# A hybrid recurrent layer on eight cores: VectorE forms the delta rule's first inverse estimate in four operations from PSUM, without GpSimd's product of decay and row scalars

## The chip, the cores and the metric

The kernel runs on the 8 cores of one Trainium2 chip. Each core has TensorE (PE; PEld are its weight loads), VectorE (DVE), ScalarE (ACT), GpSimd (POOL) and SyncE (SP, which only issues transfers), an SBUF of 128 partitions and eight PSUM banks of 128x512 float32. GpSimd doesn't reach PSUM here: all of its operands lie in SBUF. The metric is the device time in microseconds (us) of the slowest core; shorter is better. Every core runs the same program on its own data (one of 8 new sequences and 16 of the 128 sample sequences), and no core waits for another.

## What is computed

The layer normalises its input, projects it and runs two branches: an RG-LRU, which is a linear recurrence for each channel, and a gated delta rule with 8 heads of 128x128 state. The part that matters here is the delta rule in chunks (the kernel takes chunks of 128 tokens, the reference of 64; the result is the same):

```python
def gated_delta_rule_chunked(q, k, v, g, beta, S0):
    ...
    gc = jnp.cumsum(chunks(g), axis=-1)
    diff = gc[..., :, None] - gc[..., None, :]
    decay = jnp.where(causal, jnp.exp(jnp.where(causal, diff, 0.0)), 0.0)
    kb = kc * bc[..., None]
    M = jnp.where(strict, jnp.einsum('nbhik,nbhjk->nbhij', kb, kc) * decay, 0.0)
    P = -M
    Tinv = jnp.broadcast_to(jnp.eye(C, dtype=M.dtype), M.shape)
    for _ in range((C - 1).bit_length()):
        Tinv = Tinv + jnp.einsum('nbhij,nbhjk->nbhik', Tinv, P)
        P = jnp.einsum('nbhij,nbhjk->nbhik', P, P)
    u = jnp.einsum('nbhij,nbhjv->nbhiv', Tinv, vc * bc[..., None])
    w = jnp.einsum('nbhij,nbhjk->nbhik', Tinv, kb * jnp.exp(gc)[..., None])
    a_qk = jnp.where(causal, jnp.einsum('nbhik,nbhjk->nbhij', qc, kc) * decay, 0.0)
    ...
```

The triangle that is inverted is I + M. M takes the products of the keys, a scalar for each row (beta and the norm of the key) and the decay. The kernel needs -M, transposed where it suits the matmuls, as the start of a Newton iteration for the inverse.

## The kernel before, in words

**Setup and norm** (0 to about 110 us): the input is normalised, transposed into `xn`, and row sums of the decays are formed. **The loop** (about 110 to 925 us): 36 steps `t` (`NSLOT`). Work comes in 34 *units* `q`: 32 of them are a head and a quarter of the prompt (four chunks of 128 tokens, so tiles of 128 x 4 x 128), units 16 and 33 (`SQ`) carry four heads of the sample sequences each. **State and merge** (to the end): the last sample heads, the branch projections and the output projection.

The order of every engine's work is written out by hand: `pe_program`, `act_program`, `dve_program`, `pool_program` and `sp_program` are lists of calls for each step, each with the unit that it works on (`t`, `t - 1`, `t - 2`, and `lru(t)` = t + 3 for the RG-LRU's units). Each engine goes through its list in order and waits at semaphores (`wait_ge`). So a late operation holds up all that stands behind it on its engine.

What happens to one unit `q` in step t = q, around the change:
- GpSimd subtracts (`pool_dsub`, L2206) and masks (`pool_dmsk`, L2213) the decays' exponents into `dd`; ScalarE's `act_dex` (L1312) takes the exponential into `gI`, float32.
- VectorE's `dve_rk` (L1729 to L1737) makes the row scalars `nbr` (128x4) from the key norms, and right behind it runs the RG-LRU's scan `dve_lsc` (L1925).
- GpSimd's `pool_gB` (L2224) multiplies `gI` with `nbr`, each scalar repeated along 128 elements, into `gB`, 128x512 float32.
- TensorE's `pe_pk` (L743) puts keys times keys and keys times queries into banks 4 and 5 (`ps[2]`), VectorE's `dve_aqk` (L1772) multiplies the latter with `gI`, and `dve_p0` (L1761) the former with `gB` into `p0`, bfloat16. Both banks are free once `p0_ok` is up.
- GpSimd's `pool_y1` (L2233) puts ones on the diagonal of `p0`: the first estimate `yT` of the inverse. TensorE transposes it (`pe_nT`, L756) and VectorE adds -2I (`dve_nA`, L1782).
- Then six rounds improve the estimate (two for a sample unit): TensorE `pe_a` (L770), VectorE `dve_r` (L1788), TensorE `pe_b` (L779), ScalarE `act_e` (L1318). Round 1 lies in step q, rounds 2 to 6 in step q + 1, between the work for other units.

GpSimd's queue in a step, from where it matters: `pool_lig` (L2282), in steps that begin a head the weight transfers `pool_gw` and `pool_lw` (L2105, L2116, L2117: six issues), in some steps `pool_vnm` (L2265), then **`pool_gB`** (L2224), in some steps `pool_se` (L2274), `pool_lout` (L2343, which writes `lo` from the scan's result and the gate `lsg`), `pool_cast` (one transfer), `pool_qt` (L2177), `pool_lbx` (L2299), `pool_y1` (L2233), and then the next step's `pool_dsub`. ScalarE's next gate `act_lsg` (L1488) must wait until `lo` has read the last one, and TensorE's projection `pe_l0` (L647) takes the PSUM bank that `act_lsg` frees.

VectorE's queue there: `dve_rk`, `dve_lsc`, `dve_vn` (L1794), `dve_ev` (L1748), `dve_r` round 5, `dve_s32` (L1806), a tap of a convolution (`dve_conv`, L1687), `dve_aqk`, **`dve_p0`**, a tap, `dve_r` round 6, a tap, `dve_nA`, `dve_ot` (L1823), the LRU's taps (L1884) with `dve_r` round 1 between them, `dve_vn`, `dve_r` round 2.

There is one buffer each of `gI`, `gB` and `p0`, three of `nbr`. Late in the kernel, `pool_tail` uses `gB`'s memory for something else (`half`), before and after the change. The state update of the last sample heads (`dve_tail_new`, L1975) is a row of four operations for each of four tiles; it stands outside the loop.

Of the kernel before, what the change touches and what calls it, by code (L numbers as in the profile page):

```python
# [9 lines left out]
ALU = mybir.AluOpType  # L10
# [123 lines left out]
class Kernel:  # L134
# [213 lines left out]
    def signals(self):  # L348
# [36 lines left out]
        self.sqk_ok, self.ssk_ok, self.t1_ok, self.nk_ok, self.nbr_ok = (sig(n, U) for n in ("sqk_ok", "ssk_ok", "t1_ok", "nk_ok", "nbr_ok"))  # L385
        self.kt_ok, self.k16_ok, self.vt_ok, self.v2_ok = (sig(n, U) for n in ("kt_ok", "k16_ok", "vt_ok", "v2_ok"))
        self.kg_ok, self.kd_ok, self.qt_ok, self.sqq_ok = (sig(n, U) for n in ("kg_ok", "kd_ok", "qt_ok", "sqq_ok"))
        self.dd_ok, self.gI_ok, self.gB_ok = (sig(n, U) for n in ("dd_ok", "gI_ok", "gB_ok"))
        self.pk_ok, self.p0_ok, self.aqk_ok, self.y1_ok = (sig(n, U) for n in ("pk_ok", "p0_ok", "aqk_ok", "y1_ok"))
        self.p_last = self.p0_ok  # L390
        self.nT_ok, self.nA_ok = sig("nT_ok", U), sig("nA_ok", U)
# [912 lines left out]
    def act_dex(self, e, q):  # L1304
        if not unit(q):
            return
        n = len(self.gI)
        if q >= n:
            e.wait_ge(self.gB_ok.s, self.gB_ok[q - n])
            e.wait_ge(self.aqk_ok.s, self.aqk_ok[q - n])  # L1310
        e.wait_ge(self.dd_ok.s, self.dd_ok[q])
        e.activation(out=self.gI[q % n][:], in_=self.dd[q % len(self.dd)][:], func=AF.Exp).then_inc(*self.gI_ok.up(q))  # L1312
# [408 lines left out]
    def dve_rk(self, e, q):  # L1721
        if not unit(q):
            return
        t, n = self.dve_step, len(self.t1)
        if q >= n:
            e.wait_ge(self.nk_ok.s, self.nk_ok[q - n])
        e.wait_ge(self.ssk_ok.s, self.ssk_ok[q])
        t1, rr = self.t1[q % n], self.rr[0]
        e.tensor_scalar(out=t1[:], in0=self.bank(2)[:, 0:4], scalar1=EPS, scalar2=None, op0=ALU.add).then_inc(*self.t1_ok.up(q))  # L1729
        e.wait_ge(self.t1_ok.s, self.t1_ok[q])  # L1730
        v = t.of(e.reciprocal(out=rr[:], in_=t1[:]))
        if q not in SQ:
            b = back(q, len(self.nbr))
            if b is not None:
                e.wait_ge(self.gB_ok.s, self.gB_ok[b])
        e.wait_ge(t.s, v)
        e.tensor_tensor(out=self.pick(self.nbr, self.nbrS, q)[:].unsqueeze(2), in0=rr[:].unsqueeze(2), in1=self.tok(self.nbeta, q),  # L1737
                        op=ALU.mult).then_inc(*self.nbr_ok.up(q))
# [13 lines left out]
    def dve_p0(self, e, q):  # L1752
        if not unit(q):
            return
        n = len(self.p0)
        if q >= n:
            e.wait_ge(self.y1_ok.s, self.y1_ok[q - n])
        e.wait_ge(self.pk_ok.s, self.pk_ok[q])
        e.wait_ge(self.gB_ok.s, self.gB_ok[q])
        pk = self.ps[2][:].rearrange("p (c a t) -> p c a t", a=2, t=128)[:, :, 0, :]  # L1760
        e.tensor_tensor(out=self.p0[q % n][:], in0=pk, in1=self.gB[q % len(self.gB)][:], op=ALU.mult).then_inc(*self.p0_ok.up(q))  # L1761

    def dve_aqk(self, e, q):
        if not unit(q):
# [249 lines left out]
    def pool_program(self, e):  # L2014
# [3 lines left out]
        for t in range(NSLOT):  # L2018
# [15 lines left out]
            self.pool_gw(e, t - 2)  # L2034
            self.pool_lw(e, lru(t - 1))
            self.pool_vnm(e, t - 4, 1)
            self.pool_gB(e, t)
            self.pool_se(e, t - 2, 1)
            self.pool_se(e, t - 3, 3)
            self.pool_lout(e, lru(t - 2))  # L2040
# [167 lines left out]
    def pool_dmsk(self, e, q):  # L2208
# [2 lines left out]
        d, m = self.dd[q % len(self.dd)][:], (self.maskn_b if q in SQ else self.maskn)[:].unsqueeze(1).broadcast_to([128, 4, 128])  # L2211
        e.wait_ge(self.pool_step.s, self.dd_at)
        e.tensor_tensor(out=d, in0=d, in1=m, op=ALU.add).then_inc(*self.dd_ok.up(q))  # L2213

    def pool_gB(self, e, q):
        if not unit(q):
            return
        n = len(self.gB)
        if q >= n:
            e.wait_ge(self.p0_ok.s, self.p0_ok[q - n])  # L2220
        e.wait_ge(self.gI_ok.s, self.gI_ok[q])
        e.wait_ge(self.nbr_ok.s, self.nbr_ok[q])
        nb = self.pick(self.nbr, self.nbrS, q)[:].unsqueeze(2).broadcast_to([128, 4, 128])
        e.tensor_tensor(out=self.gB[q % n][:], in0=self.gI[q % len(self.gI)][:], in1=nb, op=ALU.mult).then_inc(*self.gB_ok.up(q))  # L2224

    def pool_y1(self, e, q):
        if not unit(q):
# [417 lines left out]
```

## Time and profile before

| What | us |
|---|---|
| Time before, median of 3 runs | 1302.22 (1298.31 to 1327.6) |
| The profiled execution, its time | 1303.95 |
| Its span, slowest core (core 0) | 1302.3 |
| Spans of the eight cores | 1302.3, 1293.6, 1287.4, 1296.1, 1297.9, 1281.1, 1295.4, 1288.7 |
| Mean granted TensorE clock of the cores | 0.936 to 0.947 |

The span goes from the first to the last instruction of a core; the time holds a little more around it. The profile gives every instruction its start, its duration and its line, and lists for idle time which operation ended it. A clock of 1.00 is the higher of TensorE's two levels (2.4 GHz) granted all the time. All rows below are of core 0. A step is numbered by its unit: step 8 is the one in which unit 8's `p0` is formed.

### The profile page before, as it was taken

What the parts mean: (1) busy time and instruction counts of PE and PEld (TensorE: products, weight loads), DVE (VectorE), ACT (ScalarE), POOL (GpSimd) and SP (SyncE); (2) the same over time, 40 slices, a digit from 0 to 9 for tenths busy, and PEclk for the clock granted to TensorE, in tenths of its full rate; (3) what the DMA queues carried; (4) which work ended last, traced back from release to release, by engine and by line L of the source; (5) the groups of instructions that cost most, each with busy time, mean ns of one, the idle gap of its engine ahead of it and who ended that gap; (6) DMA issues with size and microseconds to landing.
All of it is one profiled execution on the core that took longest, in us unless ns stands there. A gap on an engine that the chain in (4) does not pass through costs nothing.

```text
span 1302.3 us, 28660 instructions; the slowest of 8 cores (1281.1 to 1302.3 us)
## 1 busy us (share of the span) xinstructions
PE 1043.4 (80%) x7379; PEld 595.6 (46%) x7379; DVE 875.4 (67%) x1814; ACT 848.0 (65%) x1618; POOL 760.3 (58%) x945
## 2 busy tenths in 40 slices
PE   2664778888788777878878877876589999999994
PEld 2342445444445444444545444444246544445572
DVE  3653899999999977889888998997324522222221
ACT  3653889888888787777878787877331234444463
POOL 3233687877868787787887887776323223223332
PEclk9767999999999889999999999988688999999997
DMA  9702162362542442353463161353895431213221
GB/s 201 189 5 46 29 95 53 57 89 38 79 69 44 77 99 47 76 91 70 83 112 81 34 121 42 70 111 55 176 307 162 129 122 56 95 62 97 98 89 74
DMA packets 90188, 118.17 MB, mean 91 GB/s; under 512 B 8521, under 2 KB 62921, under 8 KB 88754
## 3 DMA queue, kind: packets, MB, share of 16 engines
q1 hardware_dynamic: 78002, 92.71, 26.8%
q0 software_dynamic: 12032, 23.63, 14.3%
q8 instruction: 69, 1.13, 0.4%
q14 instruction: 85, 0.70, 0.2%
HBM read 112.16 MB, written 38.27 MB: 116 GB/s over the span
## 4 chain that ended last, share of the span: by engine, by line
PE 46%; issue 15%; DVE 13%; ACT 11%; POOL 8%; DMA 5%; POOLq 1%; DVEq 0%; ACTq 0%; SPq 0%
PE ps L953 18%; PE ps L613 5%; PE ps L1070 4%; PE ps L620 4%; DVE s_cv L1687 4%; DMA s_Er<-row_scratch 2%; DVE s_rw L1788 2%; DMA s_xt<-xp 2%; ACT s_yT L1318 2%; PE ps L770 2%; ACT L1358 2%; PE ps L779 2%; PE ps L993 1%; ACT s_rs L1358 1%; ACT s_cv L1194 1%
## 5 line engine op out<-in xcount | busy, mean ns | idle before, releaser
L1687 DVE SCALAR_TENSOR_TENSOR s_cv<-ps,s_vecs,s_cv 128x509 f32<-128x509 f32 (+2 forms) x288 | 212.8, 739 | 20.5 <-ACT s_cv L1194 17.8
L613 PE MATMUL ps<-s_xn,s_gw 128*128 128x512 bf16 x512 | 142.9, 404 | 38.0 <-DVE s_zc L1693 21.3
L1788 DVE TENSOR_TENSOR s_rw<-ps,s_p2I 128x512 bf16<-128x512 f32 x196 | 134.0, 683 | 34.4 <-PE ps L770 33.8
L1318 ACT CAST s_yT<-ps 128x512 bf16<-128x512 f32 x192 | 111.8, 582 | 59.5 <-PE ps L779 58.7
L620 PE MATMUL ps<-s_xn,s_gw 128*128 128x512 bf16 x512 | 140.5, 399 | 1.7 <-ACT s_wT L1334 1.3
L2003 DVE SCALAR_TENSOR_TENSOR s_ms<-s_ms,ps 128x512 f32<-128x512 f32 (+2 forms) x80 | 47.5, 606 | 94.6 <-PE ps L953 79.0
L2388 POOL TENSOR_TENSOR s_yt<-s_yt,s_xr 128x1024 f32<-128x1024 f32 x17 | 40.1, 2356 | 112.9 <-DVE s_yt L2010 112.9
L770 PE MATMUL ps<-s_nA,s_yT 128*128 128x128 bf16 x768 | 75.7, 222 | 32.3 <-ACT s_yT L1318 29.4
L1519 ACT ACTIVATE s_ms<-ps 128x512 f32<-128x512 f32 (+2 forms) x80 | 40.0, 533 | 92.5 <-PE ps L953 72.3
L2010 DVE SCALAR_TENSOR_TENSOR s_yt<-s_yt,s_ssD,s_npb 128x1024 f32<-128x1024 f32 x17 | 22.6, 1328 | 112.3 <-ACT s_ssD L1138 112.3
L2375 POOL TENSOR_TENSOR s_mgd<-s_ms 128x512 bf16<-128x512 f32 (+2 forms) x40 | 44.0, 1105 | 91.9 <-DVE s_ms L2003 91.9
L1194 ACT ACTIVATE s_cv<-ps,s_vecs 128x509 f32<-128x509 f32 (+1 forms) x96 | 65.8, 687 | 45.2 <-PE ps L620 44.7
L779 PE MATMUL ps<-s_yT,s_rw 128*128 128x128 bf16 x768 | 77.2, 225 | 11.1 <-DVE s_rw L1788 10.7
L770 PEld LDWEIGHTS ps<-s_nA,s_yT 128*128 128x128 bf16 x768 | 53.8, 99 | 70.5 <-issue 48.0
L647 PE MATMUL ps<-s_xn,s_lw 128*128 128x512 bf16 x256 | 69.8, 397 | 15.3 <-ACT s_lsg L1488 14.7
L613 PEld LDWEIGHTS ps<-s_xn,s_gw 128*128 128x128 bf16 x512 | 45.0, 102 | 80.2 <-issue 51.0
L1530 ACT COPY s_yt<-ps 128x512 f32<-128x512 f32 x34 | 19.8, 586 | 83.8 <-PE ps L1070 83.8
L1884 DVE SCALAR_TENSOR_TENSOR s_xc<-ps,s_vecs,s_xc 128x509 f32<-128x509 f32 (+2 forms) x96 | 71.3, 742 | 3.6
L2186 POOL TENSOR_TENSOR s_kg<-s_k,s_egc 128x512 bf16<-128x512 bf16 x34 | 35.7, 1050 | 60.5 <-ACT s_k L1302 60.5
L654 PE MATMUL ps<-s_xn,s_lw 128*128 128x512 bf16 x256 | 69.1, 394 | 0.0
L620 PEld LDWEIGHTS ps<-s_xn,s_gw 128*128 128x128 bf16 x512 | 48.1, 102 | 45.4 <-issue 11.8
L779 PEld LDWEIGHTS ps<-s_yT,s_rw 128*128 128x128 bf16 x768 | 53.5, 100 | 28.9 <-issue 23.3
(344 smaller groups left out, 3022.3 us busy)
## 6 DMA issues: line engine op xcount, KB each, us to landing
s_Gr<-row_scratch SPq DMA_DIRECT2D x34, 256.0 KB, 3.7
s_Er<-row_scratch SPq DMA_DIRECT2D x34, 256.0 KB, 6.0
s_xt<-xp SPq DMA_DIRECT2D x16, 512.0 KB, 10.8
s_gw<-winr POOLq DMA_DIRECT2D x32, 256.0 KB, 7.8
s_xr<-xp SPq DMA_DIRECT2D x16, 512.0 KB, 4.2
yp<-s_yt SPq DMA_DIRECT2D x16, 512.0 KB, 2.9
s_s<-sgS SPq DMA_DIRECT2D x24, 256.0 KB, 6.6
o_sgs<-s_s SPq DMA_DIRECT2D x24, 256.0 KB, 4.5
```

The costliest lines, as they stand in the source:

```text
L613: e.matmul(self.bank(b), lhsT=self.gw[h % 2][j][:, k, :], rhs=self.xn[:, k, s * 512:s * 512 + 512], start=(k == 0), stop=False)
L620: ins = e.matmul(self.bank(self.z_bank[(j, q)]), lhsT=self.gw[h % 2][j][:, k, :], rhs=self.xn[:, k, s * 512:s * 512 + 512], start=False, s ...
L647: e.matmul(self.bank(b), lhsT=self.lw[g % 2][j][:, k, :], rhs=self.xn[:, k, s * 512:s * 512 + 512], start=(k == 0), stop=False)
L654: ins = e.matmul(self.bank(self.z_bank[("l%d" % j, r)]), lhsT=self.lw[g % 2][j][:, k, :], rhs=self.xn[:, k, s * 512:s * 512 + 512], start= ...
L770: ins = e.matmul(self.bank(3)[:, c * 128:(c + 1) * 128], lhsT=y[:, c, :], rhs=nA[:, c, :], start=True, stop=True)
L779: ins = e.matmul(self.bank(3)[:, c * 128:(c + 1) * 128], lhsT=self.rw[0][:, c, :], rhs=y[:, c, :], start=True, stop=True)
L953: ins = e.matmul(self.bank(self.bank_of[(s, c, j)])[:, 0:n], lhsT=self.mw[c][:, j, k, :], rhs=x, start=(k == 0), stop=(k == KC - 1))
L1194: e.activation(out=self.cv[j][0][:, a:512], in_=self.bank(self.z_bank[(j, q)])[:, a:512], func=AF.Identity, scale=self.vecs[:, blk:blk + 1 ...
L1318: e.copy(out=self.pick(self.yT, self.yTS, q)[:], in_=self.bank(3).rearrange(G3, t=128)).then_inc(*self.y_ok.up((q, k)))
L1687: ins = e.scalar_tensor_tensor(out=out[:, sh:512], in0=z[:, 0:512 - sh], scalar=w, in1=out[:, sh:512], op0=ALU.mult, op1=ALU.add)
L1788: e.tensor_tensor(out=self.rw[0][:], in0=self.bank(3).rearrange(G3, t=128), in1=self.p2I[:].unsqueeze(1).broadcast_to([128, 4, 128]), op=A ...
L1884: ins = e.scalar_tensor_tensor(out=xc[:, sh:512], in0=z[:, 0:512 - sh], scalar=wc(i), in1=xc[:, sh:512], op0=ALU.mult, op1=ALU.add)
```

## The change

`dve_p0` no longer reads `gB`. It takes the keys' product from PSUM, multiplies it with the row scalar `nbr` and with the decay `gI` in one `scalar_tensor_tensor` for each of the four chunks, as a scalar operand is one number for each partition and so one chunk's. `pool_gB` and its semaphore are gone; who waited for `gB_ok` (the next `act_dex`, the write of `nbr` three units on) waits for `p0_ok`.

```diff
--- before.py
+++ after.py
@@ -385,7 +385,7 @@
         self.sqk_ok, self.ssk_ok, self.t1_ok, self.nk_ok, self.nbr_ok = (sig(n, U) for n in ("sqk_ok", "ssk_ok", "t1_ok", "nk_ok", "nbr_ok"))
         self.kt_ok, self.k16_ok, self.vt_ok, self.v2_ok = (sig(n, U) for n in ("kt_ok", "k16_ok", "vt_ok", "v2_ok"))
         self.kg_ok, self.kd_ok, self.qt_ok, self.sqq_ok = (sig(n, U) for n in ("kg_ok", "kd_ok", "qt_ok", "sqq_ok"))
-        self.dd_ok, self.gI_ok, self.gB_ok = (sig(n, U) for n in ("dd_ok", "gI_ok", "gB_ok"))
+        self.dd_ok, self.gI_ok = (sig(n, U) for n in ("dd_ok", "gI_ok"))
         self.pk_ok, self.p0_ok, self.aqk_ok, self.y1_ok = (sig(n, U) for n in ("pk_ok", "p0_ok", "aqk_ok", "y1_ok"))
         self.p_last = self.p0_ok
         self.nT_ok, self.nA_ok = sig("nT_ok", U), sig("nA_ok", U)
@@ -1306,7 +1306,7 @@
             return
         n = len(self.gI)
         if q >= n:
-            e.wait_ge(self.gB_ok.s, self.gB_ok[q - n])
+            e.wait_ge(self.p0_ok.s, self.p0_ok[q - n])
             e.wait_ge(self.aqk_ok.s, self.aqk_ok[q - n])
         e.wait_ge(self.dd_ok.s, self.dd_ok[q])
         e.activation(out=self.gI[q % n][:], in_=self.dd[q % len(self.dd)][:], func=AF.Exp).then_inc(*self.gI_ok.up(q))
@@ -1732,7 +1732,7 @@
         if q not in SQ:
             b = back(q, len(self.nbr))
             if b is not None:
-                e.wait_ge(self.gB_ok.s, self.gB_ok[b])
+                e.wait_ge(self.p0_ok.s, self.p0_ok[b])
         e.wait_ge(t.s, v)
         e.tensor_tensor(out=self.pick(self.nbr, self.nbrS, q)[:].unsqueeze(2), in0=rr[:].unsqueeze(2), in1=self.tok(self.nbeta, q),
                         op=ALU.mult).then_inc(*self.nbr_ok.up(q))
@@ -1756,9 +1756,14 @@
         if q >= n:
             e.wait_ge(self.y1_ok.s, self.y1_ok[q - n])
         e.wait_ge(self.pk_ok.s, self.pk_ok[q])
-        e.wait_ge(self.gB_ok.s, self.gB_ok[q])
-        pk = self.ps[2][:].rearrange("p (c a t) -> p c a t", a=2, t=128)[:, :, 0, :]
-        e.tensor_tensor(out=self.p0[q % n][:], in0=pk, in1=self.gB[q % len(self.gB)][:], op=ALU.mult).then_inc(*self.p0_ok.up(q))
+        e.wait_ge(self.gI_ok.s, self.gI_ok[q])
+        e.wait_ge(self.nbr_ok.s, self.nbr_ok[q])
+        pk = self.ps[2][:].rearrange("p (c a t) -> p c a t", a=2, t=128)
+        nb, g = self.pick(self.nbr, self.nbrS, q), self.gI[q % len(self.gI)]
+        for c in range(4):
+            ins = e.scalar_tensor_tensor(out=self.p0[q % n][:, c, :], in0=pk[:, c, 0, :], scalar=nb[:, c:c + 1], in1=g[:, c, :],
+                                         op0=ALU.mult, op1=ALU.mult)
+        ins.then_inc(*self.p0_ok.up(q))
 
     def dve_aqk(self, e, q):
         if not unit(q):
@@ -2034,7 +2039,6 @@
             self.pool_gw(e, t - 2)
             self.pool_lw(e, lru(t - 1))
             self.pool_vnm(e, t - 4, 1)
-            self.pool_gB(e, t)
             self.pool_se(e, t - 2, 1)
             self.pool_se(e, t - 3, 3)
             self.pool_lout(e, lru(t - 2))
@@ -2211,17 +2215,6 @@
         d, m = self.dd[q % len(self.dd)][:], (self.maskn_b if q in SQ else self.maskn)[:].unsqueeze(1).broadcast_to([128, 4, 128])
         e.wait_ge(self.pool_step.s, self.dd_at)
         e.tensor_tensor(out=d, in0=d, in1=m, op=ALU.add).then_inc(*self.dd_ok.up(q))
-
-    def pool_gB(self, e, q):
-        if not unit(q):
-            return
-        n = len(self.gB)
-        if q >= n:
-            e.wait_ge(self.p0_ok.s, self.p0_ok[q - n])
-        e.wait_ge(self.gI_ok.s, self.gI_ok[q])
-        e.wait_ge(self.nbr_ok.s, self.nbr_ok[q])
-        nb = self.pick(self.nbr, self.nbrS, q)[:].unsqueeze(2).broadcast_to([128, 4, 128])
-        e.tensor_tensor(out=self.gB[q % n][:], in0=self.gI[q % len(self.gI)][:], in1=nb, op=ALU.mult).then_inc(*self.gB_ok.up(q))
 
     def pool_y1(self, e, q):
         if not unit(q):
```

## Rows read from the trace of the kernel before

**Rows 1.** The page, part 1: busy us (share of the span) and instructions.
```profile
PE 1043.4 (80%) x7379; PEld 595.6 (46%) x7379; DVE 875.4 (67%) x1814; ACT 848.0 (65%) x1618; POOL 760.3 (58%) x945
```

**Rows 2.** Windows of core 0: us, each engine's busy us, clock, DMA share, GB/s.
```profile
110.00:435.00 325.00, 258.88 (x2070) 148.02 (x2071) 293.11 (x630) 267.80 (x510) 242.20 (x329) 0.97 0.38 60
435.00:903.00 468.00, 371.64 (x2928) 218.27 (x2925) 408.70 (x856) 367.04 (x726) 370.35 (x470) 0.96 0.41 78
```

**Rows 3.** Waits, whole run: us in total, times, longest us.
```profile
DVE s_rw L1788 <- PE ps L770: 33.8, 70, 2.1
...
DVE s_nA L1782 <- PE ps L756: 20.6, 23, 10.2
...
ACT s_lsg L1488 <- POOL s_lo L2343: 19.7, 23, 2.5
...
PE ps L756 <- POOL s_yT L2233: 17.5, 24, 1.9
```

**Rows 4.** The chain of waits, 134 to 903 us: shares by line; pieces: start us, us.
```profile
by line: issue 23.1%; PE ps L613 7.2%; PE ps L620 6.5%; DVE s_cv L1687 5.5%; DVE s_rw L1788 3.4%; ACT L1358 2.7%; ACT s_yT L1318 2.7%; PE ps L770 2.6%; PE ps L779 2.4%; POOL s_gB L2224 1.5%; PE ps L654 1.5%; ACT s_rs L1358 1.4%; POOL s_lo L
...
231.09 1.27 POOL s_gB L2224
...
594.02 0.67 DVE s_p L1761
...
897.66 1.14 POOL s_gB L2224
```

**Rows 5.** Groups of GpSimd by line: shapes xcount | busy us, mean ns | idle before.
```profile
L2224 POOL TENSOR_TENSOR s_gB<-s_gI,s_nbr 128x512 f32<-128x512 f32 x32 | 55.2, 1726 | 19.6 <-DVE s_nbr L1737 19.6
```

**Rows 6.** Timeline, step 8: start us, us, operation, [idle before <-releaser].
```profile
300.17 1.72 DVE L1925 TENSOR_TENSOR_SCAN s_lh<-s_la,s_lh,s_lb 128x512 f32<-128x512 f32 x1
...
300.79 1.94 POOL L2224 TENSOR_TENSOR s_gB<-s_gI,s_nbr 128x512 f32<-128x512 f32 x1
...
302.69 1.27 POOL L2343 TENSOR_TENSOR s_lo<-s_lh,s_lsg 128x512 bf16<-128x512 f32 x1
...
304.10 0.60 ACT L1488 ACTIVATE s_lsg<-ps 128x512 f32<-128x512 f32 x1 [0.68 <-POOL s_lo L2343]
...
304.76 0.67 DVE L1761 TENSOR_TENSOR s_p<-ps,s_gB 128x512 bf16<-128x512 f32 x1
...
305.36 0.73 DVE L1687 SCALAR_TENSOR_TENSOR s_cv<-ps,s_vecs,s_cv 128x510 f32<-128x510 f32 x1
...
306.39 0.69 DVE L1788 TENSOR_TENSOR s_rw<-ps,s_p2I 128x512 bf16<-128x512 f32 x1 [0.30 <-PE ps L770]
...
306.88 0.64 POOL L2233 TENSOR_SCALAR_AFFINE_SELECT s_yT<-s_p 128x512 bf16<-128x512 bf16 x1
...
308.15 0.69 DVE L1782 TENSOR_TENSOR s_nA<-ps,s_m2I 128x512 bf16<-128x512 f32 x1 [0.34 <-PE ps L756]
```

**Rows 7.** Timeline, step 6, which loads weights.
```profile
256.29 1.10 POOL L2224 TENSOR_TENSOR s_gB<-s_gI,s_nbr 128x512 f32<-128x512 f32 x1
...
258.89 0.60 ACT L1488 ACTIVATE s_lsg<-ps 128x512 f32<-128x512 f32 x1 [1.54 <-POOL s_lo L2343]
...
261.09 0.69 DVE L1788 TENSOR_TENSOR s_rw<-ps,s_p2I 128x512 bf16<-128x512 f32 x1 [1.10 <-PE ps L770]
```

**Rows 8.** Instructions of three lines: ns min/median/max, first and last start us.
```profile
L1975 DVE SCALAR_TENSOR_TENSOR s_s<-s_s,s_eglS,ps x32: 339/342/348, 973.5 to 994.1; 128x128 f32<-128x128 f32 x32
...
L1687 DVE SCALAR_TENSOR_TENSOR s_cv<-ps,s_vecs,s_cv x288: 729/739/751, 111.7 to 905.6; 128x509 f32<-128x509 f32 x48, 128x511 f32<-128x511 f32 x48, 128x510 f32<-128x510 f32 x48
...
L1713 DVE SCALAR_TENSOR_TENSOR s_cvS<-s_zpS,s_vecs,s_cvS x72: 334/640/1441, 132.7 to 896.2; 128x128 f32<-128x128 f32 x72
```

**Rows 9.** Timeline of VectorE: eight state updates in a row.
```profile
978.77 2.16 DVE L1975 SCALAR_TENSOR_TENSOR s_s<-s_s,s_eglS,ps 128x128 f32<-128x128 f32 x8 [3.10 <-PE ps L1028]
```

**Rows 10.** Timeline of VectorE, step 9.
```profile
331.29 0.69 DVE L1782 TENSOR_TENSOR s_nA<-ps,s_m2I 128x512 bf16<-128x512 f32 x1 [0.26 <-PE ps L756]
```

**Rows 11.** The chain of waits, 880 to 960 us: the last row transfer.
```profile
903.33 28.54 DMA s_Er<-row_scratch
```

## Prediction

> **What bounds the kernel now.** First the page's first part, busy time of each engine: no engine is full over the whole run [rows 1]. So I cut the run by stage. The loop of 36 steps lies between about 110 and 903 us; in its first part VectorE is busy 293.11 of 325 us (90%) and GpSimd 242.20 (75%), in its second 408.70 of 468 (87%) and 370.35 (79%) [rows 2]. The reader is to see there that VectorE is the fullest engine and still has no bound of its own: about a tenth of its time is gaps. After 903 us the state and merge stages follow, which the change doesn't touch.
>
> Then the waits, for who makes the gaps [rows 3]. Three of them lead back to GpSimd being late at the place of the change. ScalarE waits 19.7 us (23 times) for the product `lo` (L2343) before it can free a PSUM bank with `lsg`; TensorE waits 17.5 us (24 times) for `y1` (L2233), and VectorE 20.6 us (23 times) for TensorE's transpose of it before `nA`. One of the latter is a single wait of 10.2 us near the end, so 10.4 us lie in the loop.
>
> Last the chain of waits over 134 to 903 us [rows 4]. GpSimd's product gB holds 1.5% of it, 769 us x 0.015 = 11.5 us. I counted nine steps in which it is a piece of 1.14 to 1.27 us (the first at 231.09, the last at 897.66). The VectorE operation that the change makes longer is a piece of the chain once, for 0.67 us at 594.02. This is the main evidence: what goes lies on the path, and what grows mostly lies beside it.
>
> **What is removed.** 34 GpSimd products: 32 of them are busy for 55.2 us, 1726 ns each [rows 5], so that all 34 make 58 to 59 us. One took 1.94 us where VectorE's scan was beside it [rows 6] and 1.10 where it wasn't [rows 7]; the queue gets back one or the other in each step. But the next product in GpSimd's queue, `lo`, needs the scan's result, and that bounds the gain. In step 8 [rows 6] the scan ends at 300.17 + 1.72 = 301.89 and `lo` starts at 302.69: it can come 0.80 us earlier, no more. In a step that loads weights, such as step 6 [rows 7], the DMA issues make GpSimd late, the scan is long done, gB takes 1.10 us, and `lo` comes about 1.0 us earlier.
>
> **What is added.** VectorE's one operation of 128x512 becomes four of 128x128. Its start to the next start is 305.36 - 304.76 = 0.60 us [rows 6]. For four small ones in a row the nearest row is the state update L1975: the same kind of operation, one operand in PSUM, one in SBUF, a scalar for each partition; eight take 2.16 us, one alone 0.342 [rows 8, 9]. So (2.16 - 0.34)/7 = 0.26 us from start to start, four take 1.04, and the step pays 0.44 us more, in 34 steps 15.0 us. The low end is nothing: the same 512 elements pass through the same engine, so there is no gain, and the four would have to run without a gap. The high end is the operation L1713 with both tensors in SBUF, whose time spreads from 0.334 to a median of 0.640 us, which I put down to GpSimd beside it [rows 8]: 0.30 more for each of 136, another 41 us. I take 0.44, for L1975 is the nearest row, and L1687, with one tensor in PSUM, one in SBUF and a scalar, stays between 729 and 751 ns in all 288 of its runs [rows 8], whatever GpSimd did.
>
> The Trainium skill speaks against the change here: "VectorE: DVE Perf Modes", section "The TRN2 errata", says that each instruction pays a fixed part, so that many small tiles pay it many times; with its formula for PSUM sources (120 cycles plus the elements, at 0.96 GHz) four of 128 take 1.03 us and one of 512 takes 0.66. By it the added work would be 0.375 us a step and 12.8 us in all, an estimate from that page, against 15.0 from the rows.
>
> The new waits cost nothing: nbr is VectorE's own product from earlier in the same step, which gB had to wait for too, and the decay is already waited for by aqk just ahead. The ScalarE exponential of the next step now waits for p0 in place of gB. It waits for aqk, right ahead of p0, already, and `ol`, `la`, the LRU tap, a copy of y and `oe` lie ahead of it in ScalarE's queue, so p0 is long done. The write of nbr looks three units back. GpSimd's `y1` waits for p0 as before; were GpSimd on time, p0's 0.44 us would show there, and behind it stand the next step's decay and the first products of the next unit.
>
> **One ordinary step, worked out (step 8, [rows 6]).** GpSimd is 0.80 us earlier from `lo` on. ScalarE's `lsg` waited 0.68 us for `lo`: all of it goes. VectorE's p0 now ends at 304.76 + 3 x 0.26 + 0.34 = 305.88. `y1` was at 306.88 with GpSimd's queue never idle, so it starts at 306.08, still because of the queue and not of p0. VectorE is 0.44 us later after p0; before `r` it had waited 0.30, so `r` is 0.14 later; before `nA` it had waited 0.34 for TensorE, so that `nA` comes at 308.15 - 0.34 + 0.14 = 307.95, 0.20 us EARLIER than now. The step gains between 0.20 us (VectorE) and 0.68 (ScalarE); I take 0.5 for it and its like. What is late next in such a step is VectorE's own stream.
>
> **A step with weight loads (step 6, [rows 7]).** `lsg` waited 1.54 us, and `lo` is 1.0 earlier; VectorE's `r` waited 1.10 behind this. Of the 1.0 us the longer p0 takes 0.44 of cover: gain 0.56.
>
> **The sum.** Steps 2, 6, 10, 19 and 27 are like step 6 (`r` waited over 1 us in each, 2.1 at the most [rows 3]): 5 x 0.56 = 2.8 us. The nine steps with gB as a long piece of the chain: 9 x 0.5 = 4.5. In the other twenty VectorE is 0.44 later behind p0 with few waits to cover it, as step 9 with 0.26 [rows 10], but most meet another `r` that waits for TensorE (33.8/70 = 0.48 us on average [rows 3]); by my choice four of them pay in full, 4 x 0.44 = 1.8. Net 2.8 + 4.5 - 1.8 = 5.5 us. The profiled execution took 1303.95 us (its span 1302.3 and 1.65 around it), so 1298.5 on its scale; it lies 1.7 above the median of 1302.22, which gives 1296.7. I forecast **1297 us**.
>
> **The rivals.**
> *VectorE paces the loop (slower).* It is 90% busy, and in steps 3, 5, 7, 9, 11 and 13 it has at most the 0.26 us of step 9 as a wait right behind p0 [rows 10]. If its stream sets each step, it decides from the point where those waits are shorter than 0.44: the step pays the 15.0 us and gets back at most the 10.4 before `nA`, so +4.6 to +15.0, middle +10: 1312. Against it: p0 is on the chain once. Chance 0.20.
> *GpSimd's lateness is worth more.* All of the 11.5 us on the chain go, and the 19.7 us of `lsg` waits pull more steps together, at no price on VectorE: -15 to -20, 1285. Against it: the scan still holds `lo`. Chance 0.14.
> *The gain is made and lost at the end of the loop.* The transfer of the last row block takes 28.54 us to land [rows 11], behind other transfers. If those set its time, what the loop won is waited away: 1302. Against it: the other transfers are issued by the same steps and move with them. Chance 0.12.
> *The four operations collide with GpSimd* as L1713 does: +20 to +41 less 5, 1329. Against it are the 288 runs of L1687. Chance 0.03.
> The forecast itself holds 0.51.
>
> **Numbers.** The range from 1284 to 1312 takes in the larger gain and most of the slower case; it leaves out the upper part of that case, the collision, and noise of the clock: the cores' spans lie between 1281.1 and 1302.3 us in one execution. Two per cent, about what a measurement of this kernel can tell from no change, is 26 us: more than any case but the collision gives. So faster by over 2% has 0.03, within 2% 0.93, slower by over 2% 0.04.
>
> **What would show it.** Right: L1761 gone and four operations of about 0.34 us, 0.26 apart, in its place; the wait of `lsg` for `lo` down from 19.7 us to under 8; the wait for `y1` down from 17.5 to under 8; `nA` in step 8 no later than now against aqk; GpSimd's busy time some 58 us lower and VectorE's 15 higher (by 23 if the overlap of four records of 0.34 us counts twice). The steps like 6 shorter by half a microsecond. Wrong: steps 3, 5, 7 longer by 0.4 us and VectorE's waits before `r` gone with no shorter loop (VectorE paces it); small operations of over 0.4 us; or a loop that ends earlier and a last transfer that lands no earlier.

## The result and the profile after

The changed kernel took 1290.49 us (1290.03 to 1291.34, six runs) beside 1301.81 for the kernel before on the same chip: ratio 0.9928, 95% interval 0.9917 to 0.9939, which is 9.4 us (7.9 to 10.8). I had forecast 5.2 us less than the median shown and a range of 1284 to 1312. The sign is as forecast, the time lies in the range, and the gain is nearly twice the forecast one. Some executions of any of the kernels are several per cent slower than the rest (1378.02 us is among the six of the kernel before), and the ratios here and below leave them out.

In what follows "the loop" is the time from the first `aqk` to the 34th, each core by its own trace and the median of the eight: 796.8 us before, 789.6 after, so 7.2 of the gain. The stretch up to the first `aqk` was 2.3 us shorter, the one behind the last 1.4; over all the kernels of this document these two vary by 2.3 and 4.1 us with no edit in them, so I give them no cause. The loop is of one traced execution of each kernel, the ratio of many.

The page of the changed kernel, part 1 (busy us, share, instructions):

```profile
PE 1046.1 (81%) x7379; PEld 597.0 (46%) x7379; DVE 882.8 (68%) x1916; ACT 851.3 (66%) x1618; POOL 706.1 (55%) x911
```

GpSimd is 54.2 us less busy than in [rows 1], VectorE 7.4 more. The added operations, as one line of the trace:

```profile
L1764 DVE SCALAR_TENSOR_TENSOR s_p<-ps,s_nbr,s_gI x128: 333/340/351, 123.5 to 894.4; 128x128 bf16<-128x128 f32 x128
```

The reader is to see the spread: 18 ns over 128 operations, whatever GpSimd did beside them. The waits of the changed kernel, whole run, on its slowest core, core 5 (total, times, longest), to set against [rows 3]:

```profile
POOL s_lo L2336 <- DVE s_lh L1930: 45.4, 20, 4.0
...
DVE s_rw L1793 <- PE ps L770: 25.8, 54, 2.0
...
PE ps L756 <- POOL s_yT L2226: 12.9, 15, 1.9
...
DVE s_nA L1787 <- PE ps L756: 12.7, 9, 8.2
...
POOL s_yT L2226 <- DVE s_p L1764: 11.7, 13, 4.6
...
ACT s_lsg L1488 <- POOL s_lo L2336: 8.1, 13, 2.2
...
PE ps L770 <- DVE s_nA L1787: 7.7, 11, 0.8
```

GpSimd now waits for the scan ahead of `lo` in 20 steps. `lsg` waits 8.1 us in place of 19.7, TensorE for `y1` 12.9 in place of 17.5, and new in size is TensorE's wait for `nA`. Two more rows belong beside these, first of the kernel before (core 0), then of the changed one (core 5): TensorE's wait for the bank that `lsg` frees, and ScalarE's for `laa`, a GpSimd product of the RG-LRU that experiments 5 and 7 are about.

```profile
PE ps L647 <- ACT s_lsg L1488: 14.7, 18, 2.4
...
ACT s_lm L1471 <- POOL s_lm L2289: 9.1, 10, 1.5
```
```profile
ACT s_lm L1471 <- POOL s_lm L2282: 6.7, 10, 1.5
...
PE ps L647 <- ACT s_lsg L1488: 5.6, 8, 2.0
```

The first wait fell by 9.1 us, the second by 2.4 (ten times in both kernels). Step 8 of the changed kernel, core 0, to set against [rows 6] (start us, us, operation, [idle before]):

```profile
296.71 1.72 DVE L1930 TENSOR_TENSOR_SCAN s_lh<-s_la,s_lh,s_lb 128x512 f32<-128x512 f32 x1
...
298.69 1.27 POOL L2336 TENSOR_TENSOR s_lo<-s_lh,s_lsg 128x512 bf16<-128x512 f32 x1 [1.34 <-DVE s_lh L1930]
...
300.11 0.60 ACT L1488 ACTIVATE s_lsg<-ps 128x512 f32<-128x512 f32 x1 [0.15 <-POOL s_lo L2336]
...
300.70 0.68 DVE L1777 TENSOR_TENSOR s_aqk<-ps,s_gI 128x512 bf16<-128x512 f32 x1
...
301.30 1.11 DVE L1764 SCALAR_TENSOR_TENSOR s_p<-ps,s_nbr,s_gI 128x128 bf16<-128x128 f32 x4
...
302.89 0.64 POOL L2226 TENSOR_SCALAR_AFFINE_SELECT s_yT<-s_p 128x512 bf16<-128x512 bf16 x1
...
304.31 0.69 DVE L1787 TENSOR_TENSOR s_nA<-ps,s_m2I 128x512 bf16<-128x512 f32 x1
...
304.51 1.03 POOL L2282 TENSOR_TENSOR s_lm<-s_la 128x512 f32<-128x512 f32 x1
...
306.02 0.63 ACT L1471 ACTIVATE s_lm<-s_lm 128x512 f32<-128x512 f32 x1
...
307.38 0.63 ACT L1312 ACTIVATE s_gI<-s_dd 128x512 f32<-128x512 f32 x1
```

Taken from the start of `aqk` (304.16 before, which is 304.76 less 0.60; 300.70 after), `lo` moved from -1.47 to -2.01, `y1` from 2.72 to 2.19 and `nA` from 3.99 to 3.61, where VectorE no longer waits. The last three rows are of operations that my prediction didn't price: GpSimd's `laa` (written as s_lm by L2282), ScalarE's `lm`, which takes it, and, two operations further on ScalarE, the exponential `dex` of the next unit's decay (s_gI). Experiments 5 to 7 are about them.

### The profile page after: what moved, and what is told of

It reads as the page before. It is cut to its first block, busy times and chain, and to the rows that moved or that the text cites. A ratio compares the mean times of both kernels' runs of the same rounds, so it can differ in the third digit from the quotient of the medians.

```text
span 1288.8 us, 28661 instructions; the slowest of 8 cores (1274.7 to 1288.8 us)
## 1 busy us (share of the span) xinstructions
PE 1046.1 (81%) x7379; PEld 597.0 (46%) x7379; DVE 882.8 (68%) x1916; ACT 851.3 (66%) x1618; POOL 706.1 (55%) x911
## 4 chain that ended last, share of the span: by engine, by line
PE 49%; DVE 14%; issue 14%; ACT 10%; POOL 5%; DMA 5%; DVEq 1%; POOLq 0%; ACTq 0%; SPq 0%
PE ps L953 18%; PE ps L613 5%; PE ps L620 5%; PE ps L1070 4%; DVE s_cv L1687 4%; DMA s_xt<-xp 2%; DMA s_Er<-row_scratch 2%; DVE s_rw L1793 2%; PE ps L770 2%; PE ps L779 2%; ACT s_cv L1194 1%; ACT s_yT L1318 1%; ACT L1358 1%; PE ps L647 1%; PE ps L993 1%
## 5 line engine op out<-in xcount | busy, mean ns | idle before, releaser
L1687 DVE SCALAR_TENSOR_TENSOR s_cv<-ps,s_vecs,s_cv 128x509 f32<-128x509 f32 (+2 forms) x288 | 212.7, 738 | 20.0 <-ACT s_cv L1194 17.1
L613 PE MATMUL ps<-s_xn,s_gw 128*128 128x512 bf16 x512 | 142.1, 402 | 38.1 <-DVE s_zc L1693 21.8
L1793 DVE TENSOR_TENSOR s_rw<-ps,s_p2I 128x512 bf16<-128x512 f32 x196 | 133.6, 682 | 26.5 <-PE ps L770 25.8
L2008 DVE SCALAR_TENSOR_TENSOR s_ms<-s_ms,ps 128x512 f32<-128x512 f32 (+2 forms) x80 | 47.4, 606 | 95.3 <-PE ps L953 79.8
L1194 ACT ACTIVATE s_cv<-ps,s_vecs 128x509 f32<-128x509 f32 (+1 forms) x96 | 65.8, 687 | 43.6 <-PE ps L620 43.3
L613 PEld LDWEIGHTS ps<-s_xn,s_gw 128*128 128x128 bf16 x512 | 44.6, 101 | 80.3 <-issue 50.8
L647 PE MATMUL ps<-s_xn,s_lw 128*128 128x512 bf16 x256 | 71.9, 406 | 5.8 <-ACT s_lsg L1488 5.6
L654 PE MATMUL ps<-s_xn,s_lw 128*128 128x512 bf16 x256 | 70.2, 399 | 0.0
```

What stands on the lines that cost most here:

```text
L613: e.matmul(self.bank(b), lhsT=self.gw[h % 2][j][:, k, :], rhs=self.xn[:, k, s * 512:s * 512 + 512], start=(k == 0), stop=False)
L647: e.matmul(self.bank(b), lhsT=self.lw[g % 2][j][:, k, :], rhs=self.xn[:, k, s * 512:s * 512 + 512], start=(k == 0), stop=False)
L654: ins = e.matmul(self.bank(self.z_bank[("l%d" % j, r)]), lhsT=self.lw[g % 2][j][:, k, :], rhs=self.xn[:, k, s * 512:s * 512 + 512], start= ...
L1194: e.activation(out=self.cv[j][0][:, a:512], in_=self.bank(self.z_bank[(j, q)])[:, a:512], func=AF.Identity, scale=self.vecs[:, blk:blk + 1 ...
L1687: ins = e.scalar_tensor_tensor(out=out[:, sh:512], in0=z[:, 0:512 - sh], scalar=w, in1=out[:, sh:512], op0=ALU.mult, op1=ALU.add)
L1793: e.tensor_tensor(out=self.rw[0][:], in0=self.bank(3).rearrange(G3, t=128), in1=self.p2I[:].unsqueeze(1).broadcast_to([128, 4, 128]), op=A ...
```

## The experiments

All twelve kernels are the changed kernel with one edit, the last two with two. The diffs show the lines that matter. Where GpSimd's product is made again, `dex` waits for it too before it overwrites the decay. Each was timed beside the kernel before on one chip, not always the same one, so the ratios compare kernels better than their microseconds do; 0.001 is 1.3 us. To read them, one table worked out from the traces: the mean start of an operation behind `aqk` in us, over steps 2 to 29 and eight cores, the loop, and the ratio to the kernel before.

| kernel | y1 | laa | lm | dex | nA | loop | ratio (95%) |
|---|---|---|---|---|---|---|---|
| before | 2.76 | 4.64 | 5.83 | 7.16 | 4.12 | 796.8 | 1 |
| after | 2.24 | 4.14 | 5.52 | 6.86 | 3.96 | 789.6 | 0.9928 (0.9917 to 0.9939) |
| e1_both | 2.81 | 4.69 | 5.94 | 7.27 | 4.29 | 799.3 | 1.0003 (0.9986 to 1.0020) |
| e2_one_op | 2.13 | 4.07 | 5.40 | 6.74 | 3.69 | 780.7 | 0.9885 (0.9865 to 0.9905) |
| e3_behind_lo | 3.12 | 5.00 | 6.15 | 7.47 | 4.44 | 812.0 | 1.0095 (1.0075 to 1.0114) |
| e4_behind_y1 | 2.23 | 5.11 | 6.24 | 7.38 | 3.94 | 802.7 | 1.0018 (1.0008 to 1.0028) |
| e5_eight_ops | 2.52 | 4.41 | 5.73 | 7.08 | 4.33 | 799.2 | 1.0017 (1.0004 to 1.0029) |
| e12_laa_later | 2.24 | 5.39 | 6.52 | 7.63 | 3.92 | 806.8 | 1.0067 (1.0052 to 1.0083) |

**1. The new operations with the old product still made.** GpSimd makes its product at its old place and nobody reads it.

```diff
             self.pool_vnm(e, t - 4, 1)
+            self.pool_gB(e, t)
             self.pool_se(e, t - 2, 1)
```

> The four VectorE operations of the change, and GpSimd still makes its product at its old place in the queue, though nobody reads it. It is the cost without the gain. Theory 1 (GpSimd's lateness lay on the path, VectorE's added 0.44 us a step mostly beside it): 0 to +5 us against the kernel before, with y1 still starting where GpSimd's queue lets it. Theory 2 (VectorE paces the loop, and pays for each microsecond): +10 to +15 us.

Measured: 1303.26 us, ratio 1.0003. `y1` is back at 2.81, and TensorE's wait for it and ScalarE's for `lo` are near those of before (21.3 and 21.1 us, 17.5 and 19.7 before). So the four operations cost nothing that the time can show as long as GpSimd is late (the interval is 1.8 us less to 2.6 more; the loop of the trace is 2.5 longer), and all of the gain, 10 to 13 us over this kernel, is that the product is gone from its place in GpSimd's queue.

**2. The product gone, and p0 in one operation.** This one leaves out the row scalars (`beta` over the key's norm), so that its p0 is the masked product with the decay alone; `dex` gets a bias of -9 (not shown below).

```diff
-        for c in range(4):
-            ins = e.scalar_tensor_tensor(out=self.p0[q % n][:, c, :], in0=pk[:, c, 0, :], scalar=nb[:, c:c + 1], in1=g[:, c, :],
+        ins = e.tensor_tensor(out=self.p0[q % n][:], in0=pk[:, :, 0, :], in1=g[:], op=ALU.mult)
```

> The gain without the cost: no product on GpSimd, and VectorE forms the first estimate in one operation of 128x512 from PSUM and the decay. It leaves the row scalars out, and shifts the exponent by -9 so that the numbers stay small. Theory 1: at most 5 us faster than the changed kernel, since the four operations cost little there, so 1286 to 1290. Theory 2: the whole 15 us faster than the changed kernel, 1275.

Measured: 1286.95 us, ratio 0.9885, so 0.0043 below the changed kernel or 5.6 us; by the two intervals about 3 to 9, by the medians 3.5, by the loops 8.9. This is what the four operations cost in the changed kernel, of 14.7 us of VectorE time.

**3. Twice the small operations.** Eight of 128x64 in place of four of 128x128.

```diff
-        for c in range(4):
+        for c in range(8):
```

> The changed kernel with eight operations of 128x64 in place of four of 128x128: same result, VectorE busy for some 0.45 to 0.55 us more in each of 34 steps, 15 to 19 us in all. In the changed kernel VectorE no longer waits before r and nA, so it has no cover left there. Theory 1: half of it shows, +6 to +10 us against the changed kernel, 1297 to 1301. Theory 2: all of it, +15 to +19, 1306 to 1310.

Measured: 1304.57 us, 14.1 more than the changed kernel by the medians, 11.6 by the ratios and 9.6 by the loops. The eight take 0.50 us more in each step (`r` at a median of 2.79 in place of 2.29 behind `aqk`), 17 us in all, so between half and four fifths of it show. Its waits:

```profile
PE ps L756 <- POOL s_yT L2227: 27.4, 25, 2.5
...
POOL s_yT L2227 <- DVE s_p L1765: 20.8, 26, 5.1
...
PE ps L770 <- DVE s_nA L1788: 17.3, 25, 0.8
```

`y1` now waits for p0 in 26 of the 34 steps (13 in the changed kernel). By the ratios the first 15 us of VectorE time cost 5.6 and the next 17 cost 11.6, as if the cover that GpSimd's lateness gave had been used up by the change itself; by the loops, 8.9 and 9.6, the two cost the same. So that the second half is dearer is likely and not shown. I had expected 6 to 10: the time is above that, the loop within it.

**4. The product behind `lo`.**

```diff
             self.pool_lout(e, lru(t - 2))
+            self.pool_gB(e, t)
```

> Four VectorE operations, and GpSimd's unread product one place later, behind lo: lo comes early as in the changed kernel, and y1 late as before. If the gain comes through lo, the gate lsg and the bank that it frees, 1291 to 1295 us stay. If it comes through y1 and the transpose, it is gone: 1300 to 1306. I expect the first to hold two thirds of the gain: 1294 to 1297.

Measured: 1313.29 us, 12 more than before, and outside what I expected. `lo` is as early as in the changed kernel, `lsg` waits 7.8 us in place of 19.7, and the kernel is slower than the one before. At its old place the product ran while GpSimd would have waited for the scan (45.4 us in the changed kernel); behind `lo` nothing covers it, `y1` comes at 3.12, and TensorE waits 38.1 us for it. So early `lo` and `lsg`, to which my sum gave most of the gain, don't make up for a late `y1`. What they give with `y1` at its old place this run doesn't show, as `y1`, `laa` and `dex` are all 0.3 to 0.4 us later in it than in the kernel before.

**5. The product behind `y1`.**

```diff
             self.pool_y1(e, t)
+            self.pool_gB(e, t)
```

> The changed kernel, with GpSimd's product of row scalars and decay still made every step (nobody reads it), now as the last thing in GpSimd's step, behind y1. Theory 1 (only the time of y1 counts: the gain of the change is that y1, and with it nA, comes about 0.5 to 1.3 us earlier, and what GpSimd does behind y1 falls into the time in which it waits for the next step's first inputs): 1290 to 1295 us, y1 at 1.9 to 2.5 us behind the start of aqk and nA at 3.6 to 3.8, as in the changed kernel. Theory 2 (GpSimd's load of 55 us counts wherever it stands, since its first products of the next step come later and push the rest of its queue): 1300 to 1305 us, y1 at over 2.6 in steps like 4 and 8. Theory 3 (contention: the product slows VectorE's operations beside it, wherever it stands): VectorE's busy time over 886 us against 882.8.

Measured: 1303.25 us. `y1` and `nA` stand where the changed kernel has them, and the whole gain is gone all the same: so `y1` isn't the end of the matter, and theory 1 in that form fell. It doesn't follow that `y1` gave nothing to the gain: `laa` stands at 5.11 here, 0.47 later than in the kernel before. Step 4 of this kernel, core 0, `aqk` at 214.10:

```profile
216.28 0.64 POOL L2240 TENSOR_SCALAR_AFFINE_SELECT s_yT<-s_p 128x512 bf16<-128x512 bf16 x1
...
216.90 1.03 POOL L2231 TENSOR_TENSOR s_gB<-s_gI,s_nbr 128x512 f32<-128x512 f32 x1
...
218.90 1.03 POOL L2296 TENSOR_TENSOR s_lm<-s_la 128x512 f32<-128x512 f32 x1
...
220.02 0.63 ACT L1472 ACTIVATE s_lm<-s_lm 128x512 f32<-128x512 f32 x1 [0.49 <-POOL s_lm L2296]
...
221.13 0.63 ACT L1313 ACTIVATE s_gI<-s_dd 128x512 f32<-128x512 f32 x1
```

`laa` is 1.0 us late, ScalarE's `lm` waits for it (26.6 us over the run, 32 times), and `dex` starts 7.03 us behind `aqk`. In the changed kernel's step 4 these rows are `lm` at 214.03 with no wait and `dex` at 215.34, `aqk` at 208.98: 6.36. A second thing happened at once: `dmsk`, 1 us later too, came beside VectorE's `sc` (a convolution for the sample sequences), whose first operation (L1710, in this kernel L1711) went from a median of 276 to 780 ns:

```profile
L1710 DVE TENSOR_SCALAR s_cvS<-s_zpS,s_vecs x24: 269/276/1239, 128.1 to 873.8; 128x128 f32<-128x128 f32 x24
```
```profile
L1711 DVE TENSOR_SCALAR s_cvS<-s_zpS,s_vecs x24: 269/780/1281, 128.1 to 888.0; 128x128 f32<-128x128 f32 x24
```

The first row is of the changed kernel, the second of this one. Summed over the loop `sc` takes 10.6 us more. Two causes, each of the right size; experiments 6 to 8 take them apart.

**6. The product behind dmsk and fx.**

```diff
+            self.pool_gB(e, t - 1)
             self.pool_kg(e, t - 1)
```

> The changed kernel with GpSimd's unread product again, this time behind dmsk and the fx products of the next step, right ahead of kg, where GpSimd stands waiting for ScalarE's k (64 us over the run). The run with the product right behind y1 kept y1 and nA where the changed kernel has them and was still 13 us slower; in its trace the product pushes dmsk 1 us later, so that dmsk lies beside VectorE's sc in 140 cases in place of 48, and sc takes 0.86 us beside dmsk and 0.26 us alone (10.5 us in all). Theory 1 (GpSimd's own time costs nothing behind y1; only that collision did): dmsk is back where it was, sc back at 66 us over the loop, and the kernel takes 1290 to 1294 us. Theory 2 (GpSimd's 35 us of work count wherever they stand, by way of all that is queued behind them): 1299 to 1305 us.

Measured: 1339.58 us, outside both. The edit brought a wait of its own: the decay has one buffer, so ScalarE's next `dex` must now wait for the late product.

```profile
ACT s_gI L1313 <- POOL s_gB L2231: 50.7, 31, 3.5
```

As a test of GpSimd's load it is spoilt. It shows something else: `sc` was as cheap as in the changed kernel, `lm` too stood where it was, and `dex` alone, 1.6 us later (8.47), cost 49 us, 1.4 a step. A ScalarE that is late at `dex` holds up the steps.

**7. `laa` behind `dmsk`.**

```diff
-            self.pool_laa(e, lru(t - 2))
             self.pool_dmsk(e, t)
+            self.pool_laa(e, lru(t - 2))
```

> The changed kernel with GpSimd's laa behind dmsk in place of ahead of it, nothing else. With the unread product right behind y1 two things came later or longer at once: laa, for which ScalarE's lm waits, so that lm, we and the exponential dex of the decay start 0.7 us later; and dmsk, which then lies beside VectorE's sc. In this run laa ends 1.15 us later and dmsk 1.03 earlier, so that sc is not met by dmsk and ScalarE is as late as it was there. Theory A (GpSimd's queue from y1 to laa sets ScalarE's lm and dex, and ScalarE's queue is on the path: this is what the removed product gave): lm at about 5.9 us behind aqk in place of 5.05, dex at 7.0 in place of 6.37, and the kernel takes 1296 to 1303 us. Theory B (ScalarE has room; the 13 us of that run came from sc beside dmsk): the same later lm and dex, and 1288 to 1292 us.

Measured: 1309.84 us, 0.0139 or 18 us above the changed kernel, past the upper end of theory A. Nothing was added; `y1`, `nA` (3.92) and `sc` (65.3 us over the loop, 65.8 in the changed kernel) are as they were, dmsk is earlier, and only `laa` is late:

```profile
ACT s_lm L1471 <- POOL s_lm L2282: 36.9, 34, 2.6
...
PE ps L826 <- ACT s_wT L1334: 19.7, 18, 2.5
```
```profile
219.94 1.15 POOL L2217 TENSOR_TENSOR s_dd<-s_dd,s_maskn 128x512 f32<-128x512 f32 x1
...
221.06 1.03 POOL L2282 TENSOR_TENSOR s_lm<-s_la 128x512 f32<-128x512 f32 x1
...
222.19 0.63 ACT L1471 ACTIVATE s_lm<-s_lm 128x512 f32<-128x512 f32 x1 [1.08 <-POOL s_lm L2282]
```

(The waits, and the timeline of step 4, `aqk` at 215.96.) ScalarE's wait was 6.7 us in the changed kernel, and TensorE's for ScalarE's `we`, behind `lm`, was 1.3. So theory B fell: a later `laa` makes ScalarE's `lm`, `we` and `dex` late, and the steps with them. What it doesn't show is that the change gained by this route. In the kernel before, `lm` waited for `laa` ten times alone, 9.1 us in all, and in the changed kernel ten times, 6.8 on the same core. So the route was all but idle there, by these waits at most some 2 us went by it, and `laa` at 5.11 or 5.39, later than either kernel has it, is what opened it.

**8. `sc` beside `kd`.** GpSimd's `kd` ahead of the small lfx operations.

```diff
-            self.pool_lfx(e, lru(t))
             self.pool_kd(e, t - 1)
+            self.pool_lfx(e, lru(t))
```

> The changed kernel with GpSimd's kd ahead of the small lfx operations in place of behind them, nothing else. It measures the price of a VectorE operation with both inputs in SBUF beside a large GpSimd product: in the changed kernel 118 of sc's runs on the 8 cores lie beside kd and take 1.00 us, those beside the lfx operations 0.35, and 121 beside lig 0.57. Theory 1 (the VectorE stream sets the steps, and this collision is in it): sc beside kd goes, VectorE's busy time falls by some 8 to 14 us from 882.8, and the kernel takes 1278 to 1285 us. Theory 2 (VectorE's time is covered, and the steps are set by other waits): busy time falls all the same, the kernel stays at 1288 to 1292 us. A loss is possible if the lfx results, now 1 us later, are waited for by VectorE's lconv.

Measured: 1290.88 us, ratio 0.9925 (0.9907 to 0.9943), the changed kernel's time. `sc` fell by 10.9 us over the loop and VectorE's busy time to 871.8 us, both as expected, and no time came of it. Which of the theories holds isn't quite settled by that, since the edit also cost something: steps 2, 6 and 10, which load weights, are 1.2 to 1.8 us longer, as GpSimd is the late one there (in step 6 `lo` starts 0.19 us ahead of `aqk`, in the changed kernel 1.64) and `lsg` waits 13.8 us in place of 8.1. Steps 5, 7 and 11 are 1.2 to 1.4 shorter. Of the other 27, 20 are within 0.3 us of the changed kernel, as theory 2 has it: in most steps cheaper VectorE operations behind `nA` are covered.

**9. p0 ahead of aqk.**

```diff
-            self.dve_aqk(e, t)
             self.dve_p0(e, t)
+            self.dve_aqk(e, t)
```

The signal that frees the two banks moves with it, to `aqk`.

> The changed kernel, with the four operations of p0 ahead of aqk in VectorE's stream in place of behind it, so that p0 ends some 0.6 us earlier and aqk some 1.04 us later. In the changed kernel y1 starts 1.91 us behind aqk's start in most steps, at the end of p0, with VectorE unbroken up to nA at 3.61. Theory 1 (VectorE's stream now sets the step, p0's end no longer matters to the loop): within 3 us of the changed kernel, 1288 to 1293 us, with TensorE's waits for aqk longer where it is needed. Theory 2 (y1 behind p0 is still on the path, by way of TensorE's transposes and nA): 1282 to 1287 us, with the 0.6 us returned in a third of the steps.

Measured: 1288.82 us, ratio 0.9908 (0.9895 to 0.9922): theory 1's range, and too near to the changed kernel to be told from it. p0 ends 0.6 us earlier, but GpSimd isn't free then: with `aqk` 1.04 us later, `y1` stands at 1.06 + 1.04 = 2.10 on the old scale (2.24 before the edit) and `lm` at 4.45 + 1.04 = 5.49 (5.52).

**10. qt ahead of lo.**

```diff
+            self.pool_qt(e, t)
             self.pool_lout(e, lru(t - 2))
             self.pool_cast(e, t - 1)
-            self.pool_qt(e, t)
```

> The changed kernel, with GpSimd's qt ahead of lo: in steps such as 4 and 8 GpSimd stood idle for 1.34 us in front of lo, waiting for the scan, and y1 then came 0.27 us behind the end of p0. Theory 1 (y1 is at its floor, VectorE's p0, nearly everywhere, so that a GpSimd that is ready sooner gains next to nothing): 1288 to 1291 us, y1 at 1.91 in steps 4 and 8, nA unchanged at 3.61. Theory 2 (GpSimd's queue is still the late one): 1283 to 1287 us. A loss is possible where lo is late: in the steps that load weights lo had no idle time in front of it, and lsg would come about 0.3 us later, which would show as longer waits of lsg (8 us in the changed kernel).

Measured: 1323.45 us, a miss of 32 us. I took the idle time ahead of `lo` as room for `qt` and didn't look what `qt` itself waits for:

```profile
POOL s_qt L2181 <- PE ps L840: 62.3, 25, 6.3
...
ACT s_lsg L1488 <- POOL s_lo L2336: 48.6, 27, 3.3
...
PE ps L647 <- ACT s_lsg L1488: 40.4, 25, 3.1
```

`qt` waits for TensorE's L840, which comes later than the end of the scan, so `lo` comes 1.7 us later and `lsg` waits 1.8 us in each of 27 steps. That sets a bound to experiment 4: a late `lsg` does hold up TensorE, by the bank that L647 waits for. This wait is 40.4 us here, 14.7 in the kernel before and 5.6 in the changed one, so this route too was open in the kernel before.

**11. and 12. Two pairs,** meant to beat both kernels: p0 ahead of aqk with qt ahead of lo, and with kd ahead of lfx (the edits above together).

> The changed kernel with both edits: p0 ahead of aqk on VectorE, and qt ahead of lo on GpSimd. It asks for a version faster than the changed kernel. Theory 1 (VectorE's stream sets the steps): 1286 to 1292 us, no more than the better of the two edits alone. Theory 2 (y1 has two causes that hide one another, GpSimd's queue and p0's end, and only both edits together move it): 1278 to 1284 us, with y1 at 1.3 to 1.6 us behind the start of p0 in steps like 4 and 8, and nA earlier.

> A version meant to be faster than both kernels: kd ahead of lfx on GpSimd as in the run before, and p0 ahead of aqk on VectorE, which alone gave 1288.8 us against 1290.5. Theory 1: both add, 1276 to 1284 us. Theory 2 (neither is on the path): 1287 to 1291 us.

Measured: 1323.94 us for the first, the loss of `qt` unchanged; 1289.02 us (ratio 0.9907, 0.9898 to 0.9917) for the second, which is experiment 9 alone. No version was clearly faster than the changed kernel by a means that keeps the computation; VectorE's order isn't where the time lies.

## Why the prediction was right in sign and short in size

- **What goes is on the path, what grows mostly isn't: right.** Experiment 1 puts the whole gain on the product's place in GpSimd's queue, experiment 2 the cost of the added work at 5.6 of 15 us (about 3 to 9).
- **The added work, 0.44 us a step: right.** From the first p0 to the convolution behind it the trace (core 3, step 8) has 303.72 to 304.75, 1.03 us, against 0.60 for the one operation [rows 6]: 0.43. The Trainium skill's formula ("VectorE: DVE Perf Modes", section "The TRN2 errata") gives the same 1.03 for the four; for the one of 512 it has 0.66 where the rows have 0.60. The price in the sum was 1.8 us, four steps at 0.44, where experiment 2 has 5.6 (3.5 by the medians): too low.
- **The gain before that price: the step that failed.** I wrote 5 x 0.56 + 9 x 0.5 = 7.3 us. Measured is 9.4 plus 3.5 to 5.6, so 13 to 15. Against experiment 2's kernel, which has neither the product nor the added work, the loop of the kernel before is 16.1 us longer. Step by step (median of the cores) 4.9 of these lie in the five steps with weight loads, for which I had 2.8, and the other 11 or more in the rest, for which I had 4.5. So both terms were mis-sized, the one of the nine chain steps most: outside the loads too more steps gained than the nine. Steps 1, 3, 5, 7, 9 and 11 gained nothing even so (0.0 to 0.3 us longer without the product), as I had it for steps with little waiting.
- **The route that it took: in part open.** The waits that fell are the ones that I had named: `lsg` for `lo` from 19.7 to 8.1, behind it TensorE's L647 from 14.7 to 5.6, `r` from 33.8 to 25.8, TensorE for `y1` from 17.5 to 12.9, `nA` from 10.4 to 4.5 without its one long wait. What stands behind `y1`, "the next step's decay and the first products of the next unit", I had named and left out of the sum. Experiments 5 and 7 show that it has almost no room to be later, and the 9.1 and 6.8 us of `lm`'s wait that it gave some 2 us of the gain at most. How the rest divides between `lsg` and `y1` no run shows, since none moved one of them and left the other where the kernel before has it.
- **Luck.** Both sides of the sum were too small, the gain by 6 to 8 us and the price by some 2 to 4, so that the net, 5.5 against 9.4, is nearer than its terms.
- **Step 8: the direction right, the amounts off.** `y1` came 0.53 us earlier and not 0.80, as `lo` starts 0.26 us behind the end of the scan (296.71 + 1.72 = 298.43, `lo` at 298.69) and I had let it start with it; `nA` came 0.38 earlier and not 0.20.
- **Steps with weight loads: 0.56 forecast, 0.8 to 1.5 measured** (the step lengths behind steps 2, 6, 10, 19 and 27, median of the cores). Steps 7 and 11 gave 1.3 and 1.2 back, by TensorE's clock (below).
- **Signs that I named.** `lsg`'s wait under 8 us: 8.1, just missed. `y1`'s under 8: 12.9, missed; `y1` now waits 11.7 us for p0 itself. GpSimd's busy time down 58: 54.2. VectorE's up 15 or more: 7.4 by the two pages, which are of different cores, and 6.3 to 10.4 core by core; p0 itself gives 0.43 x 34 = 14.6. The scan took back some 2 us (47.4 to 44.9 over the loop on most cores), and not because no product runs beside it: in experiment 1, where it does, the scan takes 44.7. The rest I can't place.
- **The rivals.** VectorE pacing the loop was wrong for this kernel, and experiment 3 shows how near it was: half a microsecond more in each step and the gain is gone. The larger gain by GpSimd's lateness (1285) had the gain before the price nearly right, 15 to 20 us against 13 to 15, and the price, nothing, wrong. The loss at the last transfer didn't come: its chain piece begins with the loop's end and lands at 919.95 us, 931.87 before [rows 11].

```profile
892.79 27.16 DMA s_Er<-row_scratch
```

The four small operations didn't collide with GpSimd, as L1687 of [rows 8] had let expect: over the eight cores 962 of the 1088 of all units had a GpSimd operation beside them, and all took 332 to 351 ns.

## What to carry to other kernels

An operation taken out of an engine's queue moves everything behind it there, so follow that queue to each operation for which another engine's in-order stream waits, and price all of them, not only the nearest. How long each waits in the kernel before says what it can give back; how little room it has to be later is another question, and a test that makes it late answers only that one: `laa` gave 2 us at most, and cost 18 when it was made 1.25 us late. Before work is moved into a gap, look at what the moved operation itself waits for, and which buffer its reading holds.

## What the runs showed of the hardware

**TensorE's clock took back a microsecond in two early steps.** Core 0, the same operations of step 7 before and after (us, busy of PE, PEld, DVE, ACT, POOL, granted clock, DMA share, GB/s):

```profile
282.70:288.20 5.50, 3.83 (x35) 2.19 (x34) 5.38 (x12) 5.47 (x9) 5.50 (x6) 1.00 0.90 97
288.20:291.20 3.00, 2.79 (x24) 1.57 (x21) 2.38 (x6) 2.61 (x7) 0.76 (x2) 1.00 0.64 126
```
```profile
277.90:283.40 5.50, 4.02 (x35) 2.19 (x33) 5.50 (x14) 5.47 (x9) 5.16 (x6) 1.00 0.94 82
283.40:287.20 3.80, 3.80 (x19) 1.80 (x17) 2.66 (x6) 2.43 (x6) 0.33 (x2) 0.55 0.37 80
```

From 283.4 us on the changed kernel was granted 0.55 where the kernel before had 1.00, which is close to the lower level of 1.2 GHz; four matmuls of L613 took 1.86 us there and 1.02 before, ScalarE's copy waited 0.97 us for TensorE, and the step is 1.3 us longer. Ahead of it TensorE had been busy 4.02 of 5.50 us, 3.83 before. Step 11 has the like (clock 0.72 from 374 to 380 us). Over the whole loop the clock is about the same in both, so this moves single steps and isn't the result.

**VectorE beside GpSimd with all tensors in SBUF.** In the changed kernel, over the eight cores, the `sc` operation L1713 (two tensors in SBUF) takes 0.34 us on average where no GpSimd operation runs when it starts (70 runs), 0.60 where sqk does (154) and 1.00 where kd does (118; in 113 of these GpSimd's next product runs beside it too); p0, with one of its tensors in PSUM, stayed within 332 to 351 ns. The Trainium skill ("SBUF — State Buffer", section "SBUF: two separate sides") says that a VectorE operation with two SBUF inputs and a GpSimd operation that reads SBUF exclude one another for a whole instruction, and the trace agrees: what L1713 loses beside kd, 0.66 us, is less than the 1.06 of one `kd`, which had already begun. What surprised me is where such a collision is paid for: 10.9 us of it taken away in experiment 8 gave no time, in part because it lay behind `nA`, where VectorE has room in most steps, and in part because the edit made the steps with weight loads longer.
